# A ring of three weight units instead of four, and four buffers of split weights instead of three

## The diff under test

Two constants change. `RING` is the number of 1 MB units in `ring`, and how many units a load must wait back for; `PARTS` is the number of buffers in `w_parts`, and how many slots a split must wait back for. Each buffer of either tile takes 8 KB per partition, so that the memory in use stays the same. The places in the program at which splits are issued (`q + 2`) do not change.

```diff
@@ -20,8 +20,8 @@
 NB = 256
 UNIT = 8
 SLOT = 4
-RING = 4
-PARTS = 3
+RING = 3
+PARTS = 4
 NEG = -1.0e30
```

## The program it belongs to

```python
def reference(x, ...):
    x = first_block(x, ...)    # h @ w_in, RWKV-7 recurrence, band attention, two branches, w_out
    x = second_block(x, ...)   # h @ w_in, top-k sparse attention, spatial gating, w_out, ff1, relu^2, ff2
    return third_block(x, ...) # h @ w_in, pooling mixer, dilated attention, w_out, up, relu^2, down

# for example, in the third block:
        x = x + jnp.concatenate([y_pool, y_attn], axis=-1) @ w_out[l]
        h = rmsnorm(x, norm_mlp_g[l])
        x = x + jnp.square(jax.nn.relu(h @ w_up[l])) @ w_down[l]
```

## The kernel as it stood

| what | value |
|---|---|
| time, median of 3 executions | 3685.3 us (3680.89 to 3685.47) |
| the profiled execution's own time | 3682.38 us |
| its span | 3680.3 us |
| granted TensorE clock, mean | 0.979 of full speed |
| busy: TensorE matmul / VectorE / ScalarE / GpSimd | 95% / 61% / 43% / 8% |
| chain that ended last | PE 83%, DVE 10%, ACT 3%, issue 2% |
| of it `split_low` L2206 and `split_high` L2199 | 3% and 2% |
| HBM read | 581.68 MB, 160 GB/s over the span |

### One profiled run, no edit

One profiled execution on the slowest core, in us unless ns is written; L12 is line 12 of the kernel. 1 busy time (PEld: TensorE's weight loads), 2 busy tenths in 40 slices (PEclk: granted clock), 3 DMA queues, 4 the chain that ended last, 5 costly groups with the idle time before them and its releaser, 6 DMA issues.

```text
span 3680.3 us, 53405 instructions
## 1 busy us (share of the span) xinstructions
PE 3498.7 (95%) x22454; PEld 3011.4 (82%) x22454; DVE 2235.6 (61%) x3110; ACT 1583.3 (43%) x2140; POOL 307.9 (8%) x333
## 2 busy tenths in 40 slices
PE   7999989988989988999999999999989899999998
PEld 6877877777877877887888888888877788888887
DVE  4556655555757666566666546655666766446644
ACT  3444333333553444434544434444344444434444
POOL 2100121220020100000000000001111100000000
PEclk9999999999998999999999999999999999999999
DMA  5553423224643644544566656655544466656653
GB/s 172 179 172 126 151 90 112 96 81 150 204 145 110 194 149 137 172 126 148 184 183 183 193 184 186 191 183 183 172 138 149 151 181 183 194 184 188 190 183 126
DMA packets 587351, 591.44 MB, mean 161 GB/s; under 512 B 20886, under 2 KB 581350, under 8 KB 587111
## 3 DMA queue, kind: packets, MB, share of 16 engines
q1 hardware_dynamic: 587112, 588.04, 51.5%
HBM read 581.68 MB, written 6.32 MB: 160 GB/s over the span
## 4 chain that ended last, share of the span: by engine, by line
PE 83%; DVE 10%; ACT 3%; issue 2%; SPq 1%; DMA 1%; POOL 1%; ACTq 0%; DVEq 0%; POOLq 0%
PE gp L2276 48%; PE gp L2282 26%; PE sidep L1024 4%; DVE w_parts L2206 3%; ACT w_parts L2199 2%; PE sidep L516 1%; ACT lo_half L1840 0%; DVE stage L1927 0%; DVE x_parts L2071 0%; PE sidep L1545 0%; PE sidep L1544 0%; SPq L318 0%; DMA high<-bias_rows 0%; DVE smalls L92 0%; DVE stage L1931 0%
## 5 line engine op out<-in xcount | busy, mean ns | idle before, releaser
L2206 DVE TENSOR_TENSOR w_parts<-ring,w_parts 128x1024 fp32r<-128x1024 f32 x1084 | 1385.5, 1286 | 947.3 <-ACT w_parts L2199 946.7
L2199 ACT ACTIVATE w_parts<-ring 128x1024 fp32r<-128x1024 f32 x1084 | 1134.8, 1055 | 1111.8 <-PE gp L2282 1074.5
L2276 PE MATMUL gp<-x_parts,w_parts 128*128 128x512 f32 x5856 | 1531.4, 402 | 31.4 <-issue 13.6
L2276 PEld LDWEIGHTS gp<-x_parts,w_parts 128*128 128x128 f32 x5856 | 1065.1, 192 | 231.8 <-issue 28.5
L2282 PEld LDWEIGHTS gp<-x_parts,w_parts 128*128 128x128 f32 x5856 | 801.6, 192 | 63.1 <-DVE w_parts L2206 5.4
L2282 PE MATMUL gp<-x_parts,w_parts 128*128 128x256 f32 x5856 | 838.2, 286 | 3.1 <-DVE w_parts L2206 3.1
L2276 PE MATMUL gp<-ff_parts,w_parts 128*128 128x512 f32 x2816 | 717.0, 396 | 4.8 <-ACT w_parts L2199 4.8
L2276 PEld LDWEIGHTS gp<-ff_parts,w_parts 128*128 128x128 f32 x2816 | 505.5, 188 | 101.8 <-ACT w_parts L2199 5.6
L2282 PEld LDWEIGHTS gp<-ff_parts,w_parts 128*128 128x128 f32 x2816 | 386.1, 189 | 32.0
L2282 PE MATMUL gp<-ff_parts,w_parts 128*128 128x256 f32 x2816 | 395.7, 282 | 0.0
L1840 ACT ACTIVATE lo_half<-gp 128x512 f32<-128x512 f32 x255 | 152.3, 597 | 480.0 <-PE gp L2282 480.0
(11 more groups left out here) (370 smaller groups left out, 1766.6 us busy)
## 6 DMA issues: line engine op xcount, KB each, us to landing
ring<-w_in SPq DMA_DIRECT2D x220, 1024.0 KB, 5.2
ring<-w_ff SPq DMA_DIRECT2D x128, 1024.0 KB, 5.7
ring<-w_up SPq DMA_DIRECT2D x64, 1024.0 KB, 5.8
ring<-w_down SPq DMA_DIRECT2D x64, 1024.0 KB, 5.7
ring<-w_out SPq DMA_DIRECT2D x48, 1024.0 KB, 5.7
ring<-w_branch_rwkv SPq DMA_DIRECT2D x8, 1024.0 KB, 5.7
ring<-w_branch_attn SPq DMA_DIRECT2D x8, 1024.0 KB, 5.5
gate_scratch<-stage SPq DMA_DIRECT2D x16, 256.0 KB, 2.4
```

The lines of the kernel that those rows point to most:

```text
L2199: act.activation(w_parts[:, q % PARTS, 0], ring[:, u % RING, SLOT * (q % 2):SLOT * (q % 2) + SLOT, :], ACT.Copy).then_inc(high_split, 1)
L2206: v.tensor_tensor(w_parts[:, q % PARTS, 1], ring[:, u % RING, SLOT * (q % 2):SLOT * (q % 2) + SLOT, :], w_parts[:, q % PARTS, 0].bitcast(F ...
L2276: pe.matmul(gp[:, k % 2, j, :, :], w_parts[:, q % PARTS, 0, c, j * P:(j + 1) * P], operand(s, b, SLOT * n + c), start=(n == 0 and c == 0), ...
```

## Forecast, written ahead of the run

The prediction took TensorE to bound the kernel, with only its idle time able to move: 15 + 21 = 36 us gained, nothing added for the ring, so 3685 - 36 = 3649 us, between 3615 and 3684.

## Measured

Run time stayed within half a per cent, down by 0.39%.

| | before | after |
|---|---|---|
| time, median of 20 executions each | 3684.93 us (3679.44 to 3690.44) | 3670.53 us (3662.15 to 3682.46) |
| ratio to before, 95% interval | | 0.9961 (0.9955 to 0.9967) |
| the profiled execution's own time | 3682.38 us | 3670.29 us |
| its span | 3680.3 us | 3668.2 us |
| granted TensorE clock, mean | 0.979 | 0.978 |

The account below looks back on a forecast made before the run.

Parts of the forecast that it names:

- TensorE bounds the kernel, and only its idle time can move: Whole kernel: TensorE's matmuls fill 3498.7 of 3680.3 us, so at most its 182 us of idle time can move.
- Waits of the main matmuls for a split: Main matmuls waiting for split weights, 17.6 us (14.5 and 3.1): all but a few us go, 15 us gained.
- its 40 us of start and end: Start and end of the kernel: about 40 of TensorE's 182 us of idle time.
- A sixth of the other 125 us of idle time: Mostly mixer matmuls waiting for VectorE or ScalarE: a sixth of the remaining 125 us goes, 21 us gained.
- the hold of the two engines: ScalarE waits 1074.5 us before splits for TensorE, VectorE in turn; a fourth buffer, one slot (3.4 us) earlier, covers most.
- The shorter ring costs nothing: Loads into the ring start two slots later relative to their use, which still fits, so 0 us added.
- The average slack of the forecast: Ring loads: about 14.7 us from a place coming free to its next use; landing takes 5.6 us, 12.8 at most.
- The way to the other side: SyncE held in gates (189.6 us) or by mixers' loads makes weights late: a third reaching TensorE gives 3712 us; slower, chance 0.10.
- the first term: Main matmuls' waits for a split: 15 us of the 36 us forecast gain.
- the second term: A sixth of the remaining 125 us of TensorE's idle time: 21 us of the 36 us forecast gain.

## Afterwards

### Why the direction was right and the size was not

**The outcome and its main cause.** The kernel went from 3684.93 to 3670.53 us because of the fourth buffer of split weights. With the ring cut to three units and the buffers left at three it took 3684.28 us, a ratio to before of 0.9997 (0.9989 to 1.0006); the fourth buffer brought 13.75 us on top. What it took away is idle time of TensorE in sections where mixers run beside the weight products. In the profiled executions that idle time was 185.1 us with the ring alone and 169.4 with the fourth buffer, and 13.6 of these 15.7 us stand in three sections: gates (37.1 to 31.4), v2 (18.2 to 13.4) and in3 (17.9 to 14.8). Gates went from 397.8 to 390.5 us and v2 from 132.6 to 124.8; in3 kept all but 0.7 us of its length, as TensorE's busy time there rose by 2.4 us at a mean clock of 0.96 in place of 0.98.

**TensorE bounds the kernel, and only its idle time can move.** Right in the sum, and partly by luck: it was busy 3498.7 us before and 3498.8 after, and its idle time went from 181.6 to 169.4 us. But the busy time moved too, with the granted clock: by -5.2 us in gates, -3.1 in v2, +2.4 in in3, +2.6 in gb2, and the profiled execution with the ring alone had 3489.2 us in all.

**Waits of the main matmuls for a split, 17.6 us, nearly all to vanish (15 us of the 36).** This is the step that failed, and the largest part of the 21.6 us that the gain fell short. They are 18.0 us after (15.3 and 2.7), and 18.5 when no split waits for TensorE at all, so no number of buffers takes them away. 8.0 us of them are the very first slot, before which no buffer was ever in use; these stand in the first 24 us, and the forecast had counted them twice, here and in its 40 us of start and end. Others, 0.9 to 1.4 us each at the ends of the out3p and out3a blocks, were the same to 0.1 us with four buffers as with three; with VectorE's split alone cut to a quarter, two waits, of 1.9 and 1.7 us, were left of all those behind the first slot. So most of them come from the length of the splits and not from a missing buffer. The releaser named in a row of waits is the instruction that came last, not the reason why it came late.

**A sixth of the other 125 us of idle time (21 us of the 36).** Mis-sized. TensorE's waits for VectorE fell from 119.1 to 106.6 us, 12.5, of which 3.6 are one wait at the start that has nothing to do with the buffer (below) and 0.4 are waits for a split. Against the kernel with the ring alone they fell by 15.1 us (from 121.7), 1.1 of them waits for a split. So the term measured 8.5 to 14.0 us. The forecast took the hold of the two engines, 1074.5 us ahead of ScalarE's splits, to be what makes mixer steps late, and to be mostly gone with a fourth buffer. It did fall to 389.4 us, but it causes only a small part of those waits. With every wait of a split for TensorE gone, the kernel took 3667.72 us, not measurably less than with the fourth buffer. Most of the time simply moved to the next place where ScalarE must wait for TensorE, the copy at a block's end: 480.0 us there before, 1006.7 after, 1271.7 without buffer waits. What the buffers cannot reach is VectorE being busy, not held: with its split a quarter as long as well the kernel took 3605.79 us, and with both engines' splits short 3594.8. TensorE's idle time was then, with VectorE's split short, 123.8 us in place of 167.6, its waits for VectorE 73.0 in place of 104.0; about 25 us more came as less busy time, at a higher mean clock. How much of this is the split standing ahead of mixer steps and how much are earlier loads is not shown, and the 73.0 us that stay are not taken apart here.

**The shorter ring costs nothing.** Right in the sum, by luck: a price and a gain of one size met. The average slack of the forecast (14.7 us against a landing of 5.6) held nearly everywhere: of all splits after, only two of the branch section waited for a load. There SyncE first waits 13.8 us for VectorE and then issues 16 loads of 256 KB in 8.5 us, all ahead of the next unit; ScalarE waited 6.5 us for that unit, and the section took 102.8 us in place of 100.0 (104.2 with the ring alone). Of the 2.8 us, 0.7 are idle time of TensorE and 2.1 busy time at a clock of 0.95 in place of 0.97. This was given back at the start, a step the forecast did not have: with three units, the load of the fourth no longer stands ahead of five small loads that a mixer waits for. The first section fell from 189.2 to 184.0 us; in the kernel before, with only that load moved behind the small ones, it took 184.3 us and the whole 3680.23, a ratio of 0.9988 (0.9979 to 0.9997). From there the shorter ring costs 4.05 us, to 3684.28.

The Trainium skill, "DMA: Bandwidth & Descriptors", section "Queues, rings and completion order", says that on each DMA engine the descriptors of one issuing engine's ring are consumed in ring order. No run here shows that order by itself. What the traces show is the issue: with a load of 1 MB more ahead of the small ones, SyncE issued the last of them at 29.92 us, and with the ring alone at 26.68; it landed 5.03 and 4.70 us later, so that 3.2 of the 3.6 us were lost before the issue.

**The way to the other side, SyncE held in the gates section (3712 us).** In the gates section it did not come: SyncE's 16 waits there were 189.6 us before and 185.8 after, the longest 19.8, and no split waited for a load. In the branch section it did come, small: there SyncE's wait of 13.8 us and the issue of the gates' loads behind it together kept the next unit back. A held SyncE costs nothing while the units already loaded last longer than the hold.

The measured gain is thus 14.4 us against 36 forecast: the direction and the range held, the size was two and a half times too large, mostly for the 15 us of the first term, which no buffer could bring, and for the rest by the second term.

### What to carry to other kernels

A large wait ahead of an instruction only says that its engine had time to spare; ask where that engine would wait next if this wait were gone, and whether the engine that sets the end is late because this one was held or because it was busy. To tell "held" from "busy", take the hold away altogether in one run and shorten the work in another: here the first gave about what one more buffer gives, and the second 61.9 us on top, over four times the 13.75 us of the buffer. And when a ring changes length, look at the two places where averages do not speak: what its first fill stands ahead of, and where the loading engine waits or issues other large loads between its units.

### What the runs showed of the hardware

The granted clock moves single sections by about as much as the change does. In gb2 TensorE was busy 101.69 us at a mean clock of 1.00 before and 104.26 us at 0.97 after, with about the same instructions and 2.4 and 2.2 us of idle time. This need not be chance: the three kernels with three buffers all had 101.7 us there, and the one in which no split waits for TensorE had 107.2 us at 0.94. In in3 likewise 3.1 us less idle time came with 2.4 and 2.6 us more busy time, in both kernels whose splits run further ahead. With one profiled execution of each kernel, what lowers the clock there stays open. In v2 more than half of the 5.4 us gained was busy time (114.53 to 111.43) at 0.99 in place of 0.96, the idle time having shrunk by 2.3 us.

The executions of the kernel after spread over 20 us (3662.15 to 3682.46), and v2 took 130.2, 132.6 and 133.5 us in the three kernels with three buffers, so no single section of one profile is evidence for a difference of 3 us unless another run shows it too. Gates and v2 are shown on both sides: 398.4, 397.8 and 397.5 us of gates with three buffers against 390.5 and 390.9, and v2 as above against 124.8 and 125.1. The 2.5 us that rkv lost are not: it took 184.0 us without buffer waits.
